# Hybrid attention and mixture-of-experts layer: the last expert's rows normalized apart, gate/up taken slot by slot

### Which function is being tuned?

```python
for _ in range(DEPTH):
    ...
    h2 = rmsnorm(x, ffn_norm_g).reshape(b * s, d)
    x = x + moe_ffn(h2, w_router, b_router, w_gate_up, b_gate_up, w_down, b_down).reshape(b, s, d)
return rmsnorm(x, final_norm_g)

def rmsnorm(x, g):
    y = xf * lax.rsqrt(jnp.mean(xf * xf, axis=-1, keepdims=True) + NORM_EPS)
    return y * g

def expert_block(args):                      # rows of one expert, padded to 128
    gu = xb @ w_gate_up[e] + b_gate_up[e]    # 1024 -> 2048, gate and up interleaved
    gate = jnp.minimum(gu[:, 0::2], SWIGLU_LIMIT)
    up = jnp.clip(gu[:, 1::2], -SWIGLU_LIMIT, SWIGLU_LIMIT)
    act = gate * jax.nn.sigmoid(SWIGLU_ALPHA * gate) * (up + 1.0)
    return act @ w_down[e] + b_down[e]       # 1024 -> 1024, then gated and summed per row
```

### Which lines change?

Three things. Gate/up: both pairs' biases first, then each slot is read for p=0 and p=1 when it has landed, the quads after every second slot, p=1 of the last slot at the end; slots are given back two at a time (`gu_free` by 2), and the next expert's rows are turned in two halves. Gathers are always of 128 indices, without a branch. The end: once the last but one expert is scattered, the four tiles of `acc_rows` are loaded, normalized and stored while the last expert is worked on; the last expert's rows are gathered from the sums, added to its result on chip, normalized, and written into `out` by an indirect DMA, over what was stored for them. The old end remains in the branch for experts with over 128 rows (`over`), which these inputs do not take.

```diff
+        last_squares = big[:, 3072:4096]
+        end_acc = part(ring[:, 2, :], NT, D)
+        end_rows = part(ring[:, 3, :], NT, D)
...
                         load_part(e, j, j)
+                for t in range(NT):
+                    sp.wait_ge(fin_ready, t + 1)
+                    sp.dma_start(ov[:, t, :], rows[:, t, :]).then_inc(stored, 16)
             with sp.Else():
-                sp.nop()
-
-            ov = out[0].rearrange("(t p) d -> p t d", p=P)
-            for t in range(NT):
-                sp.wait_ge(fin_ready, t + 1)
-                sp.dma_start(ov[:, t, :], rows[:, t, :]).then_inc(stored, 16)
+                sp.wait_ge(down_free, 2 * (NE - 1))
+                sp.wait_ge(scattered, 16 * (NE - 1))
+                for t in range(NT):
+                    sp.dma_start(end_acc[:, t, :], acc_rows[t * P:(t + 1) * P, :]).then_inc(x_in[t], 16)
+                for t in range(NT):
+                    sp.wait_ge(fin_ready, t + 1)
+                    sp.dma_start(ov[:, t, :], end_rows[:, t, :]).then_inc(stored, 16)
             sp.wait_ge(stored, 16 * NT)
...
+            def gather_sums(slots):
+                pool.indirect_dma_start(out=xg[0:BLK], out_offset=None, in_=acc_rows,
+                                        in_offset=bass.IndirectOffsetOnAxis(ap=slots[0:BLK, 0:1], axis=0),
+                                        bounds_check=SEQ - 1, oob_is_err=False).then_inc(last_in, 16)
+
+            def write_rows(slots):
+                pool.indirect_dma_start(out=out[0], out_offset=bass.IndirectOffsetOnAxis(ap=slots[0:BLK, 0:1], axis=0),
+                                        in_=ysb[0:BLK], in_offset=None, bounds_check=SEQ - 1, oob_is_err=False
+                                        ).then_inc(last_out, 16)
...
-            by_count(1, gather, idx[1])
+            gather(idx[1], BLK)
             pool.wait_ge(acc_out, 16 * NT)
-            for i in range(NE):
+            for i in range(NE - 1):
...
-                    by_count(i + 2, gather, idx[(i + 2) % 4])
+                    gather(idx[(i + 2) % 4], BLK)
...
+                pool.wait_ge(gathered, NE * 16)
+                pool.wait_ge(paused, 2 * NE)
+                pool.wait_ge(xt_done, NE)
+                pool.wait_ge(scattered, (NE - 1) * 16)
+                pause(0)
+                gather_sums(idx[(NE - 1) % 4])
+                pool.wait_ge(last_in, 16)
+                pool.wait_ge(paused, 2 * NE + 1)
+                pool.wait_ge(last_ready, 2)
+                pool.wait_ge(stored, 16 * NT)
+                pause(1)
+                write_rows(idx[(NE - 1) % 4])
+                pool.wait_ge(last_out, 16)
...
+            def read_out(i, more):
+                if i > 0:
+                    act.wait_ge(scattered, i * 16)
+                act.wait_ge(down_free, 2 * i + 2)
+                with act.If(more):
+                    quad_y(i % 4)
+                    pair_y(i % 4)
...
+                chain[0], root_count[0] = chained, roots
+                nc.scalar.preload_act_table_set("natural_log_exp_and_others")
+                act.wait_ge(turned, 2 * NE)
+                for t in range(NT):
+                    act.wait_ge(x_in[t], 32)
+                    nc.scalar.activation(end_rows[:, t, :], end_acc[:, t, :], ACT.Square, accum_out=ssq[:, t:t + 1]
+                                         ).then_inc(ssf, 1)
+                    if t > 0:
+                        root(t - 1, 1)
+                root(NT - 1, 1)
+                read_out(NE - 1, more)
+                for half in range(2):
+                    c = slice(half * 512, half * 512 + 512)
+                    act.wait_ge(last_sum, half + 1)
+                    nc.scalar.activation(last_squares[:, c], ysb[:, c], ACT.Square, accum_out=ssq[:, NT + half:NT + half + 1]
+                                         ).then_inc(last_sq, 1)
+                root(NT, 1)
+                act.wait_ge(last_gained, 1)
+                act.wait_ge(last_rinv, 1)
+                nc.scalar.activation(ysb[:, 0:512], xg[:, 0:512], ACT.Copy, scale=rstd[:, NT:NT + 1]).then_inc(last_ready, 1)
...
+                def mean_square(t):
+                    dve.wait_ge(ssf, t + 1)
+                    nc.vector.tensor_scalar(msq[:, t:t + 1], ssq[:, t:t + 1], 1.0 / D, EPS, ALU.mult, ALU.add
+                                            ).then_inc(msq_ready, 1)
+
                 dve.wait_ge(fing_in, 16)
-                nc.vector.scalar_tensor_tensor(out=rows[:, t, :], in0=xres[:, t, :], scalar=rstd[:, t:t + 1], in1=fing,
-                                               op0=ALU.mult, op1=ALU.mult).then_inc(fin_ready, 1)
+                mean_square(0)
+                for t in range(NT):
+                    if t + 1 < NT:
+                        mean_square(t + 1)
+                    dve.wait_ge(root_ready, norms + t + 1)
+                    link(nc.vector.reciprocal(rstd[:, t:t + 1], rstd[:, t:t + 1]))
+                    nc.vector.scalar_tensor_tensor(out=end_rows[:, t, :], in0=end_acc[:, t, :], scalar=rstd[:, t:t + 1],
+                                                   in1=fing, op0=ALU.mult, op1=ALU.mult).then_inc(fin_ready, 1)
+                read_out(NE - 1, more)
+                dve.wait_ge(last_in, 16)
+                dve.wait_ge(y0_ready, NE)
+                dve.wait_ge(y1_ready, NE)
+                for half in range(2):
+                    c = slice(half * 512, half * 512 + 512)
+                    nc.vector.tensor_tensor(ysb[:, c], ysb[:, c], xg[:, c], ALU.add).then_inc(last_sum, 1)
+                for half in range(2):
+                    c = slice(half * 512, half * 512 + 512)
+                    dve.wait_ge(last_sum, 2)
+                    nc.vector.tensor_tensor(xg[:, c], ysb[:, c], fing[:, c], ALU.mult).then_inc(last_gained, 1)
+                dve.wait_ge(last_sq, 2)
+                link(nc.vector.tensor_tensor(ssq[:, NT:NT + 1], ssq[:, NT:NT + 1], ssq[:, NT + 1:NT + 2], ALU.add))
+                nc.vector.tensor_scalar(msq[:, NT:NT + 1], ssq[:, NT:NT + 1], 1.0 / D, EPS, ALU.mult, ALU.add
+                                        ).then_inc(msq_ready, 1)
+                dve.wait_ge(root_ready, norms + NT + 1)
+                nc.vector.reciprocal(rstd[:, NT:NT + 1], rstd[:, NT:NT + 1]).then_inc(last_rinv, 1)
+                dve.wait_ge(last_gained, 2)
+                dve.wait_ge(last_rinv, 1)
+                nc.vector.tensor_scalar(ysb[:, 512:D], xg[:, 512:D], rstd[:, NT:NT + 1], None, ALU.mult
+                                        ).then_inc(last_ready, 1)
...
-            def transpose_x(i):
+            def transpose_x(i, ks=range(KD)):
                 pe.wait_ge(gathered, i * 16 + 16)
-                for k in range(KD):
+                for k in ks:
                     hf, kk = k // 4, k % 4
                     o = (k // 2) * 256 + k % 2
                     last = nc.tensor.transpose(sc_bank[hf][:, kk * BLK:(kk + 1) * BLK], xg[:, o:o + 255:2], ident[:])
-                last.then_inc(xt_done, 1)
+                if ks[-1] == KD - 1:
+                    last.then_inc(xt_done, 1)
...
-            def pair_gu(i, p, x, ks):
-                for k in ks:
-                    w = gu_tile(slot_of(i, k // 2))
-                    if p == 0 and k % 2 == 0:
-                        await_part(i, k // 2)
+            def pair_part(i, p, x, j):
+                w = gu_tile(slot_of(i, j))
+                for r in range(2):
                     for h in range(2):
                         q = 2 * p + h
-                        last = nc.tensor.matmul(sc_bank[p][h * PAIR:(h + 1) * PAIR, :], x[:, k, 0:PAIR],
-                                                w[:, k % 2, q * 512:(q + 1) * 512], start=False, stop=(k == KD - 1))
-                    if p == 1 and k == 0:
+                        last = nc.tensor.matmul(sc_bank[p][h * PAIR:(h + 1) * PAIR, :], x[:, 2 * j + r, 0:PAIR],
+                                                w[:, r, q * 512:(q + 1) * 512], start=False, stop=(j == 3 and r == 1))
+                    if p == 0 and r == 0 and j == 2:
+                        last.then_inc(gu_free, 2)
+                    if p == 1 and r == 0 and j == 3:
                         last.then_inc(quad_gu_done, 1)
-                    if p == 1 and k % 2 == 1:
-                        last.then_inc(gu_free, 1)
-                    if k == KD - 1 and p == 0:
-                        last.then_inc(gu_done, 1)
                 return last
...
-            def quad_gu(i, f, x):
-                if f == 0:
+            def quad_gu(i, f, x, ks=range(KD)):
+                if f == 0 and 0 in ks:
                     await_y(i)
-                for q in range(4):
-                    nc.tensor.matmul(quad_bank[f][q * QUAD:(q + 1) * QUAD, :], onehot_of(i, QUAD),
-                                     bgu3[:, q * 512:(q + 1) * 512], start=True, stop=False)
-                for k in range(KD):
+                if 0 in ks:
+                    for q in range(4):
```

(116 more changed lines are left out.)

### What does the profiler show before the change?

The page is one execution under the profiler, slowest core; times in us unless marked ns, Lnnn a source line. Parts: engine busy times, 40 slices in busy tenths (PEclk is TensorE's granted clock), DMA queues, the critical chain, the costliest instruction groups (busy, mean ns, idle before and its releaser), DMA issues.

```text
span 1436.2 us, 18998 instructions
## 1 busy us (share of the span) xinstructions
PE 1311.2 (91%) x6926; PEld 517.4 (36%) x6926; DVE 470.3 (33%) x1292; ACT 261.3 (18%) x598; POOL 135.9 (9%) x182
## 2 busy tenths in 40 slices
PE   7999997988799999979898979989898989998983
PEld 4445545555233333323232323333232323232321
DVE  2024446536532332313232322223231323232212
ACT  2034445331010111101010101011010101010102
POOL 1000000045010001000000101010100000010100
PEclk9999998999799999999999999999999999999997
DMA  8131111045799999999999999999999999999993
GB/s 294 58 118 59 59 59 59 1 157 231 262 414 384 400 394 393 407 396 403 396 402 401 395 396 392 406 395 406 401 394 400 391 390 404 402 395 399 394 368 130
DMA packets 57277, 452.67 MB, mean 315 GB/s; under 512 B 10089, under 2 KB 10089, under 8 KB 24145
## 3 DMA queue, kind: packets, MB, share of 16 engines
q1 hardware_dynamic: 47360, 424.88, 73.0%
q0 software_dynamic: 6176, 16.79, 4.9%
q10 hardware_dynamic: 3600, 9.07, 1.7%
HBM read 438.24 MB, written 16.79 MB: 317 GB/s over the span
## 4 chain that ended last, share of the span: by engine, by line
PE 69%; DMA 26%; DVE 2%; ACT 1%; issue 1%; SPq 0%; POOLq 0%; DVEq 0%; ACTq 0%
DMA ring<-in_w_gate_up_dram 24%; PE bank L1464 22%; PE bank L1511 9%; PE bank L1488 8%; PE bank L1264 8%; PE bank L1346 4%; PE bank L1261 4%; PE bank L1526 4%; PE bank L1424 2%; PE bank L1284 1%; PE bank L1321 1%; PE bank L1303 1%; PE bank L1454 1%; PE bank L1494 1%; DMA h_rows<-ring 1%
## 5 line engine op out<-in xcount | busy, mean ns | idle before, releaser
L1464 PE MATMUL bank<-ring,big 128*64 128x512 f32 x2048 | 484.0, 617 | 63.4 <-DMA ring<-in_w_gate_up_dram 60.7
L1464 PEld LDWEIGHTS bank<-ring,big 128*64 128x64 f32 x2048 | 144.8, 140 | 343.2 <-issue 250.8
L1511 PE MATMUL bank<-ring,big 128*64 128x512 f32 x1024 | 235.5, 597 | 0.0
L1124 DVE TENSOR_SCALAR big<-bank 128x256 f32<-128x256 f32 x64 | 27.2, 425 | 366.4 <-PE bank L1464 366.4
L1488 PE MATMUL bank<-ring,big 128*32 128x512 f32 x1024 | 118.7, 618 | 0.0
L1264 PE MATMUL bank<-ring 128*128 128x512 f32 x256 | 112.6, 597 | 0.0
L1511 PEld LDWEIGHTS bank<-ring,big 128*64 128x64 f32 x1024 | 68.7, 136 | 121.0 <-issue 114.2
L704 ACT ACTIVATE big<-big 128x256 f32<-128x256 f32 x64 | 26.7, 417 | 364.0 <-DVE big L1124 364.0
L462 POOL TENSOR_TENSOR pausing<-onesrow 1x1 f32<-1x1 f32 x65 | 12.8, 197 | 845.7 <-PE bank L1424 569.1
L1160 DVE TENSOR_SCALAR big<-bank,gate 64x512 f32<-64x512 f32 x32 | 24.1, 752 | 178.6 <-PE bank L1511 178.3
L712 ACT COPY big<-bank 128x256 f32<-128x256 f32 x64 | 24.2, 377 | 281.7 <-PE bank L1494 281.7
(11 more groups left out here) (198 smaller groups left out, 1081.1 us busy)
## 6 DMA issues: line engine op xcount, KB each, us to landing
ring<-in_w_gate_up_dram SPq DMA_DIRECT2D x128, 2048.0 KB, 27.0
ring<-in_w_down_dram SPq DMA_DIRECT2D x64, 2048.0 KB, 25.5
ring<-in_w_in_dram SPq DMA_DIRECT2D x6, 2048.0 KB, 14.4
ring<-in_w_out_dram SPq DMA_DIRECT2D x2, 2048.0 KB, 8.1
ring<-in_x_dram SPq DMA_DIRECT2D x4, 512.0 KB, 6.0
ring<-negc_rows ACTq DMA_DIRECT2D x1, 2048.0 KB, 7.3
h_rows<-ring ACTq DMA_DIRECT2D x4, 512.0 KB, 4.2
acc_rows<-ring ACTq DMA_DIRECT2D x4, 512.0 KB, 10.5
```

The costliest lines, as they stand in the source:

```text
L1464: last = nc.tensor.matmul(sc_bank[p][h * PAIR:(h + 1) * PAIR, :], x[:, k, 0:PAIR], w[:, k % 2, q * 512:(q + 1) * 512], start=False, stop=( ...
L1511: last = nc.tensor.matmul(down_bank[half * PAIR:(half + 1) * PAIR, :], actT[:, q // 2, jj, (q % 2) * PAIR:(q % 2 + 1) * PAIR], w[:, q % 2, ...
```

### How long did it take before?

| | us |
|---|---|
| median of 3 runs | 1436.86 (1435.99 to 1437.50) |
| the profiled execution, its own time | 1438.05 |
| its span in the trace | 1436.2 |
| TensorE busy | 1311.2 (91%) |
| VectorE busy | 470.3 (33%) |
| ScalarE busy | 261.3 (18%) |
| GpSimd busy | 135.9 (9%) |
| the queue of weights (q1), share of the span | 73.0% |

### What happened to the run time?

Faster: a run takes 1.5% less time than it did.

The changed kernel takes 1415.81 us (median, 1414.59 to 1416.79) against 1436.73 us before: ratio 0.9852, 95% interval 0.9841 to 0.9864, 21 us less. The forecast was 13 us less, with 1416 to 1431 us as the range.

What follows compares the result with a forecast made beforehand. The prediction took the stream of weights to bound the expert stage, with the DMA engines fully busy. It summed 3 us at expert 0 and 10 us at the end to 13 us less, 1423.5 us, range 1416 to 1431.

Steps and rivals of the forecast that it cites:

- The expert stage is bound by the stream of weights: Expert stage, 600 to 800 us: weights at 399 GB/s keep DMA engines fully busy while TensorE works 183 of 200 us.
- The DMA engines are fully busy, so the stream can't gain inside: Inside an expert: whatever TensorE gains is lost, except where the weight stream stands still and behind its end.
- Always gathering 128 indices costs GpSimd a little, off the path: Gathers on GpSimd: always taking 128 indices costs a little time, off the path; no size given.
- Two slots free before the queue runs dry, 3 us for the whole stream: Expert 0: slots taken one by one leave two free at about 384 us, worth about 3 us.
- the pause at expert 0: From 385 to 395 us the stream stands still, DMA share 0.68, all nine slots full until the first is given back.
- TensorE ends 4.4 us earlier, as three quarters of the second pass lie ahead of the last arrival, and the new end brings the rest, 10 us in all: Behind the last weights: TensorE ends near 1408.6 instead of 1413.0 us, the kernel about 1426 against 1436.2, 10 us less.
- the early rows behind the last turn: At the end: ScalarE begins these rows near 1405 us; its squares with roots end near 1412, VectorE's gains near 1414.
- The strongest way to the other side: About 15 experts with a third part: slot waits drop TensorE's clock to 1.2 GHz, about 1450 us; slower 0.05.

Runs made afterwards that it cites:

- changed with five under way: The changed kernel, but SyncE issues a weight load only once the load five before it has landed: 1415.9 us, ratio 0.9858.

### Why the kernel became faster, and why the prediction was wrong

The cause of the 21 us is the part of the change that the prediction called a small cost off the path: every gather of an expert's rows is issued with 128 indices instead of 64, 96 or 128 by count. Those two lines alone, put into the kernel before, gave 1416.65 us against 1437.78; the whole change gave 1415.81 against 1436.73; the whole change without them gave 1436.86. With the branch by count kept and 128 indices in each arm the time was 1416.34 us, so it is the number of indices in the transfer.

Point by point:

- **"The expert stage is bound by the stream of weights."** Right. Between 600 and 800 us the DMA engines moved 399 GB/s before, 414 in the changed kernel and 412 with the gathers alone changed, and with these TensorE ended 21.4 us earlier.
- **"The DMA engines are fully busy, so the stream can't gain inside."** This step failed. A DMA share of 1.01 was taken for a limit. It is the time in which packets are under way: it was 1.01 at 399 GB/s and 1.01 at 414. The Trainium skill, in "Perfetto Trace Analysis", section "Identifying the Most-Contended Engine", says to use HBM utilization for DMA instead of occupancy, as 16 DMA engines make occupancy misleading. These windows agree that the occupancy misleads.
- **"Always gathering 128 indices costs GpSimd a little, off the path."** Wrong in kind, and the 21 us that the sum lacked. On GpSimd it was even a gain: a gather's issue took 1.04 instead of 1.02 us, and without the branch the idle time ahead of 31 gathers fell from 58.3 to 16.2 us in all. The transfer is off the chain of waits, but it shares the DMA engines with the weights, which set the end. It was priced on the engine that issues it, and not on the engines that carry it. The padding indices are out of range and move no row, but they add packets. The queues before, and below them with the gathers alone changed (packets, MB, share of the 16 engines' span; q1 has the weights and most other direct loads, q0 the indirect transfers):

```profile
q1 hardware_dynamic: 47360, 424.88, 73.0%
q0 software_dynamic: 6176, 16.79, 4.9%
```

```profile
q1 hardware_dynamic: 47360, 424.88, 72.5%
q0 software_dynamic: 7680, 16.79, 4.7%
```

  The 1504 packets more are small ones: over all queues, those under 512 B rose from 10089 to 11592. The weights' own packets and bytes are the same, but took 72.5% of 1415.3 us instead of 73.0% of 1436.2, about 1026 instead of 1048 us. These 22 us, give or take a microsecond for the rounding, are as much as the whole gain: on the average a packet of the weights took less time.

- **"Two slots free before the queue runs dry, 3 us for the whole stream."** The pause went away, the 3 us did not come. With the gate/up part alone the kernel took 1437.04 us, as before. (With all four slots given back only at the end of the pass the changed kernel took 1420.36 us, about 4.5 us more, and moved 257 instead of 378 GB/s between 370 and 400 us. That would fit a pause long enough to cost time, but its rate later was a little lower too, 408 and 405 GB/s against 412 and 407.) The weights' last bytes show where the 3 us went. DMA windows at the end of the kernel before, and below them of the kernel with the gate/up part alone:

```profile
1380.00:1384.00 4.00, 4.00 (x26) 1.93 (x22) 2.53 (x6) 0.79 (x2) 0.00 (x0) 1.00 0.98 418
1384.00:1388.00 4.00, 4.00 (x22) 1.37 (x20) 0.21 (x1) 0.00 (x0) 0.00 (x0) 1.00 1.01 428
1388.00:1392.00 4.00, 4.00 (x22) 1.38 (x20) 0.75 (x1) 0.69 (x1) 0.62 (x2) 1.00 1.00 416
1392.00:1396.00 4.00, 2.25 (x12) 0.54 (x10) 0.00 (x0) 0.00 (x0) 1.06 (x2) 1.00 0.90 297
1396.00:1400.00 4.00, 4.00 (x22) 1.41 (x20) 1.61 (x4) 0.42 (x1) 0.00 (x0) 1.00 0.27 84
1400.00:1404.00 4.00, 4.00 (x20) 1.38 (x18) 0.00 (x0) 0.37 (x1) 0.00 (x0) 1.00 0.14 57
1404.00:1408.00 4.00, 3.90 (x20) 1.34 (x18) 1.61 (x4) 0.51 (x2) 0.00 (x0) 1.00 0.03 12
```

```profile
1380.00:1384.00 4.00, 3.85 (x22) 1.27 (x20) 0.75 (x1) 0.68 (x1) 0.18 (x1) 1.00 0.79 328
1384.00:1388.00 4.00, 2.79 (x14) 0.77 (x12) 0.00 (x0) 0.00 (x0) 1.50 (x2) 1.00 0.86 308
1388.00:1392.00 4.00, 2.11 (x10) 0.43 (x6) 0.00 (x0) 0.00 (x0) 0.00 (x0) 1.00 0.63 205
1392.00:1396.00 4.00, 3.52 (x16) 1.06 (x16) 0.00 (x0) 0.00 (x0) 0.00 (x0) 1.00 0.54 226
1396.00:1400.00 4.00, 2.79 (x16) 0.94 (x16) 0.67 (x2) 0.21 (x1) 0.00 (x0) 1.00 0.44 182
1400.00:1404.00 4.00, 3.37 (x18) 1.03 (x14) 2.55 (x7) 0.90 (x3) 0.00 (x0) 1.00 0.20 86
1404.00:1408.00 4.00, 2.81 (x14) 1.00 (x14) 0.00 (x0) 0.38 (x1) 0.00 (x0) 1.00 0.10 43
```

  The stream does not stop at once, it fades: 0.14 of 16 engines is the work of about two. They are not slow in it: 57 GB/s at 0.14 and 43 GB/s at 0.10 come to 407 and 430 GB/s for a full share, about as much as the 428 at 1.01 of the full stream. In the kernel with the gate/up part alone the fade begins earlier (a share of 0.79 from 1380 us, where the kernel before has 0.98), and the remainder drags on to the same window. Added up over the seven windows, the engines idle for 10.7 us before and for 13.8 us with the gate/up part alone, 3.1 us more. That is what the pause at expert 0 had come to (10 us at a share of 0.68, so 3.2 us): the idle time moved from the pause into the fade. It would fit a few engines that have more left than the others and decide the end in both kernels, which is argued, not shown. With only the gathers changed the fade reaches 0.01 at 1384 us, some 20 us earlier:

```profile
1376.00:1380.00 4.00, 4.00 (x22) 1.34 (x18) 1.60 (x4) 0.42 (x1) 0.00 (x0) 1.00 0.26 103
1380.00:1384.00 4.00, 4.00 (x22) 1.47 (x22) 0.23 (x1) 0.37 (x1) 0.00 (x0) 1.00 0.14 57
1384.00:1388.00 4.00, 3.91 (x20) 1.27 (x18) 1.37 (x4) 0.79 (x2) 0.00 (x0) 1.00 0.01 4
```

- **"TensorE ends 4.4 us earlier, as three quarters of the second pass lie ahead of the last arrival, and the new end brings the rest, 10 us in all."** Not reached. The last arrival that the forecast had in mind was that of the gate/up weights, for which TensorE waited last in the kernel before:

```profile
1373.44 22.06 DMA ring<-in_w_gate_up_dram
```

  With the gate/up part alone it waited last for the down weights, which landed at 1407.15 us (36.54 us after their issue), and ended at 1411.4 instead of 1413.0 us in the profiled execution, 1.6 us earlier. The last expert's normalization apart gave 2.4 us alone (1434.75 against 1437.11), and with the gate/up part 0.9 us of 1437.78, inside the uncertainty. The forecast had ScalarE begin the early rows behind the last turn, with the sums already there. They were not: in the changed kernel the reload of the sums is issued while the weights still fade out, and lands 17.84 us later, where the same reload behind everything took 3.07 us. TensorE's down matmuls then wait 2.16 us for the last weights too. From the landing of the reload, 1392.3 us, to the end are 22.5 us, and VectorE is still at the early rows at 1398.3 us, when TensorE has been done since 1395.6: the new end is bound by that reload, not by TensorE.
- **The strongest way to the other side**, a fall of TensorE's clock from waits slot by slot, did not occur: the granted clock between 600 and 1200 us was 0.99 to 1.00 after and 0.96 to 0.97 before. It did not decide the time either way: the kernel with the gathers alone changed, 1416.65 us, had a mean clock of 0.964 over its profiled span, and the one with the gate/up part alone, 1437.04 us, had 0.977.

The measured gain is 21 us and not 13 because one that was put at nothing stood in for two that did not come. That the forecast of less time held was luck: its reasons were wrong. (Its sum is also a little off in itself: 13 us less than 1436.86 is 1423.9, not 1423.5 us.)

What stays open is how the number of indices reaches the weights' pace. Four runs of the changed kernel, with gathers and scatters each by count or of 128 (1436.86, 1415.81, 1441.62 and 1462.03 us), show that gathers of 128 relieve the stream by about 21 us and scatters of 128 burden it by about 25 us, each independent of the other. But the two do not look alike. The weights' queue in the changed kernel, and below it with scatters of 128 too:

```profile
q1 hardware_dynamic: 47936, 426.97, 73.3%
```

```profile
q1 hardware_dynamic: 47936, 426.97, 72.7%
```

72.7% of 1439.4 us against 73.3% of 1414.8 are some 9 us more, out of 24.6 us between these two executions. The rest shows as idle engines (a share of 0.98 from 800 to 1200 us, where the changed kernel has 1.01 and 1.00), while with the gathers the time of the weights' packets changed by as much as the whole effect. That a different number of indices lays the rows on other DMA engines, and so evens out or worsens what a few of them have to do, is only argued: no trace here names the engine of a packet. The Trainium skill, in "DMA: Bandwidth & Descriptors", section "Latency and other measured facts", says that DMA engines 7 and 15 are usually slower than the others in traces, and gives the rings of the software queue as a best guess for the cause. No run here shows this: in the fade a few engines have work left, but they move as much for their share as all do in the full stream.

### What carries over to other kernels?

Where a kernel lives off a saturated weight stream, read the rate in GB/s and the way the stream fades at its end, not the DMA share: a share of 1.00 can still hide 3%. Price small transfers by what they do to the engines that all transfers share; here the index count of a gather that moves the same rows was worth 21 us, and that of a scatter 25 us the other way, so try both directions apart. And run the parts of a combined change alone: two of these three, each with a plausible account, were worth 2.4 us at most.

### What was unexpected of the hardware?

- An indirect gather of 128 indices with the padding out of range let the DMA engines move 412 GB/s with the direct loads beside it, and gathers of the same rows with 64, 96 or 128 indices by count at 399 GB/s (600 to 800 us).
- An accumulating scatter does the reverse: with 128 indices the stream ran at 390 GB/s in place of 412 between 800 and 1000 us, and the time rose from 1415.81 to 1441.62 us.
- Padding indices move no row but add small packets: 31 gathers of 128 instead of by count raised the packets of the indirect queue from 6176 to 7680 at the same 16.79 MB.
- Neither earlier slots nor a deeper queue changed the rate by more than about 1%: gate/up loads took 27.0, 35.8, 25.9 and 34.5 us (medians) to land (before, gate/up part alone, changed with five under way, changed), at 399, 399, 408 and 412 GB/s between 800 and 1000 us.
- A reload of 2 MB issued while the weights faded out took 17.84 us, while the DMA share fell from 0.96 (1375 to 1380 us) to 0.10 (1390 to 1395 us); behind the stream it took 3.07 us.
